# Router logits of a mixture-of-experts layer taken from rows before their norm

### What does this kernel compute?

```python
def ln_affine(x, g, b):
    xf = x.astype(jnp.float32)
    mu = jnp.mean(xf, -1, keepdims=True)
    var = jnp.mean(jnp.square(xf - mu), -1, keepdims=True)
    y = (xf - mu) * lax.rsqrt(var + LN_EPS) * g.astype(jnp.float32) + b.astype(jnp.float32)
    return y.astype(x.dtype)
...
    x = ln_affine(DEEPNORM_ALPHA * x + g1 * (merged @ p['w_o'][l]), p['ln1_g'][l], p['ln1_b'][l])
    h = ln_plain(x) * (1 + sc2) + sh2      # ln_plain: the norm without g and b
    y = hier_moe(h, p['w_coarse'][l], p['b_coarse'][l], p['w_fine'][l], p['b_fine'][l],
                 p['w_gate_up'][l], p['w_down'][l])
...
# hier_moe: top-1 of 4 groups by h @ w_coarse + b_coarse, then the top 2 of the 4 experts
# in the group by h @ w_fine + b_fine (20 logits per token); silu(g) * u experts, weighted sum
```

### Which lines change?

The logits of a tile are taken from `y`, the row before its first norm, in place of `x1`. The gain of the first norm is multiplied into the router weights, and its mean, root and bias become corrections of the logits, so each tile has four small corrections where it had two. TensorE turns `y` as soon as its sum is done. `y` is kept in `xr`, where the residual came in, and the next residual of that buffer is loaded after the norm. The product with the router weights has the 20 weight columns (padded to 32) as its stationary side and the turned tile as the moving side, and writes the eight steps to four column groups of 32; ScalarE copies the four partial sums, and one product with a 0/1 matrix adds them and turns them back. The second root of a tile and the first root of the next are taken by one chain on two columns (`rsqrt`; below). The `h2` rows of the last two tiles are finished after `mask`. Two more small loads come ahead of the loads of shift and scale. The two tables that routing needs are counted on the same semaphore as these loads.

```diff
...
-        mod_c = sb("shift2_scale2_rows", [4 * KD, P], F32, s4b)
-        w_rm = sb("router_weights_modulated", [P, KD, 4, NR], F32, s4b)
-        l_row = sb("logit_rows", [P, 4, NR], F32, s4b)
+        mod_c = sb("shift2_scale2_ln1_rows", [6 * KD, P], F32, s4b)
+        w_rm = sb("router_weights_modulated", [P, KD, 8, NR], F32, s4b)
+        w_ra = sb("router_weights_padded", [P, KD, 2, 32], F32, s4b)
+        l_parts = sb("logit_parts", [P, P], F32, s4b)
+        pick_l = sb("logit_pick", [P, NR], F32, s4b)
+        l_row = sb("logit_rows", [P, 8, NR], F32, s4b)
         y_sum = sb("y_sums", [P, NT, 3], F32, s4b)
...
 
 
         tail_no, n = {}, N_PJ + 4 * NT
+
+        def tail(*key):
+            tail_no[key] = N_PJ + 4 * NT + len(tail_no)
+
         for tt in range(NT):
-            tail_no["wo", tt, 0] = n
-            n += 1
+            tail("wo", tt, 0)
             if tt >= 2:
-                tail_no["L", tt - 2] = n
-                n += 1
-            tail_no["wo", tt, 1] = n
-            n += 1
+                tail("L", tt - 2)
+            tail("wo", tt, 1)
             if tt < 2:
-                tail_no["rows" if tt else "columns"] = n
-                n += 1
-        tail_no["L", NT - 2], tail_no["L", NT - 1] = n, n + 1
-        n += 2
+                tail("rows" if tt else "columns")
+            if tt:
+                tail("parts", tt - 1)
...
             def load_x(tt):
                 if tt >= 2:
-                    sp.wait_ge(ya_done, tt - 1)
+                    sp.wait_ge(x1_done, tt - 1)
+                    sp.wait_ge(tr_ready, TR_H + tt - 1)
                 src = t["x_prompt"][0] if tt == PROMPT else t["x_sample"][0, tt * P:(tt + 1) * P]
                 sp.dma_start(xr[:, tt % 2], src).then_inc(x4_in[tt % 2], 16)
...
             def square_row(tt, layer):
 
                 act.wait_ge(row_sum, 2 * tt + layer + 1)
-                act.activation(rows[:, tt], yb[:, tt % 2], ACT.Square, bias=row_m[:, tt, layer:layer + 1],
+                act.activation(rows[:, tt], (yb if layer else xr)[:, tt % 2], ACT.Square, bias=row_m[:, tt, layer:layer + 1],
                                accum_out=row_q[:, tt, layer:layer + 1]).then_inc(row_sq, 1)
 
             def copy_turned(tt):
                 n = TR_H + tt
                 act.wait_ge(tr_ready, n + 1)
                 if tt:
-                    act.wait_ge(pj_ready, tail_no["L", tt - 1] + 1)
+                    act.wait_ge(pj_ready, tail_no["parts", tt - 1] + 1)
                 act.copy(h2t[:].rearrange("p k q -> p (k q)"), turned(n)[:]).then_inc(tr_free[n % 2], 1)
+
+            def copy_parts(tt):
+                n = tail_no["parts", tt]
+                act.wait_ge(pj_ready, n + 1)
+                act.copy(l_parts[:], bank(n)[:, 0:P]).then_inc(pj_free[n % 4], 1)
 
             for tt in range(NT):
                 if tt:
                     copy_turned(tt - 1)
+                    copy_parts(tt - 1)
                 square_row(tt, 0)
+                if tt == NT - 1:
+                    copy_turned(tt)
+                    copy_parts(tt)
                 square_row(tt, 1)
-            copy_turned(NT - 1)
 
             act.wait_ge(exp_in, 1)
...
             rest_merged(NT - 1)
             split_lo(NB - 1)
 
-            def root(tt, layer):
-                c = slice(layer, layer + 1)
-                dve.wait_ge(row_sq, 2 * tt + layer + 1)
-                link(dve.tensor_scalar(va4[:], row_q[:, tt, c], 1.0 / D, EPS, ALU.mult, ALU.add))
-                rsqrt_column(dve, link, row_r[:, tt, c], va4[:], hf4[:], sh4[:])
+            row_qf, row_rf = [x[:].rearrange("p t i -> p (t i)") for x in (row_q, row_r)]
+
+            def roots(begin, end):
+
+                n = end - begin
+                dve.wait_ge(row_sq, end)
+                link(dve.tensor_scalar(va4[:, 0:n], row_qf[:, begin:end], 1.0 / D, EPS, ALU.mult, ALU.add))
+                if n == 1:
+                    rsqrt_column(dve, link, row_rf[:, begin:end], va4[:, 0:1], hf4[:, 0:1], sh4[:, 0:1])
+                else:
+                    rsqrt(dve, link, row_rf[:, begin:end], va4[:, 0:n], hf4[:, 0:n], sh4[:, 0:n])
 
             def first_sum(tt):
                 cnd = 0 if tt == PROMPT else 1
-                y = yb[:, tt % 2]
+                y = xr[:, tt % 2]
                 if tt >= 2:
                     dve.wait_ge(x1_st[tt % 2], 16 * (tt // 2))
-                    dve.wait_ge(tr_ready, TR_H + tt - 1)
                 for h in range(2):
                     n = tail_no["wo", tt, h]
                     dve.wait_ge(pj_ready, n + 1)
                     c = slice(h * CW, (h + 1) * CW)
-                    dve.tensor_tensor(y[:, c], bank(n), bc[:, cnd, 0, c], ALU.mult).then_inc(pj_free[n % 4], 1)
+                    dve.tensor_tensor(yb[:, tt % 2, c], bank(n), bc[:, cnd, 0, c], ALU.mult).then_inc(pj_free[n % 4], 1)
                     dve.wait_ge(pj_free[n % 4], n // 4 + 1)
                     if h == 0:
                         dve.wait_ge(x4_in[tt % 2], 16 * (tt // 2 + 1))
-                    last = dve.scalar_tensor_tensor(y[:, c], xr[:, tt % 2, c], ALPHA, y[:, c], ALU.mult, ALU.add,
+                    last = dve.scalar_tensor_tensor(y[:, c], y[:, c], ALPHA, yb[:, tt % 2, c], ALU.mult, ALU.add,
                                                     accum_out=y_sum[:, tt, h:h + 1])
                 last.then_inc(ya_done, 1)
             def first_norm(tt):
                 y = yb[:, tt % 2]
-                root(tt, 0)
-                link(dve.scalar_tensor_tensor(y, y, row_m[:, tt, 0:1], ln1[:, 0], ALU.add, ALU.mult))
+                link(dve.scalar_tensor_tensor(y, xr[:, tt % 2], row_m[:, tt, 0:1], ln1[:, 0], ALU.add, ALU.mult))
                 dve.scalar_tensor_tensor(y, y, row_r[:, tt, 0:1], ln1[:, 1], ALU.mult, ALU.add,
                                          accum_out=y_sum[:, tt, 2:3]).then_inc(x1_done, 1)
...
             def modulate_router():
 
-                n = tail_no["columns"]
+                n = tail_no["columns",]
                 dve.wait_ge(pj_ready, n + 1)
                 cols = bank(n)[:, 0:4 * KD].rearrange("p (c m k) -> p k c m", c=2, m=2)
+                gain, bias = [over(bank(n)[:, q * KD:(q + 1) * KD], 2, [P, KD, NR]) for q in (4, 5)]
                 for i in range(4):
                     last = dve.scalar_tensor_tensor(w_rm[:, :, i], over(cols[:, :, i % 2, 1 - i // 2], 2, [P, KD, NR]), 0.0 if i >= 2 else 1.0,
                                                     w_rt[:], ALU.add, ALU.mult)
+                link(last)
+                for c in range(2):
+                    dve.tensor_tensor(w_rm[:, :, 4 + c], w_rm[:, :, c], gain, ALU.mult)
+                    dve.tensor_tensor(w_ra[:, :, c, 0:NR], w_rm[:, :, c], gain, ALU.mult)
+                    last = dve.tensor_tensor(w_rm[:, :, 6 + c], w_rm[:, :, c], bias, ALU.mult)
                 last.then_inc(pj_free[n % 4], 1)
 
             def take_rows():
 
-                n = tail_no["rows"]
+                n = tail_no["rows",]
                 dve.wait_ge(pj_ready, n + 1)
-                both = bank(n)[:, 0:4 * NR].rearrange("p (i e) -> p i e", e=NR)
-                link(dve.tensor_copy(l_row[:, 0:2], both[:, 0:2]))
-                dve.tensor_tensor(l_row[:, 2:4], both[:, 2:4], over(b_rt[:], 1, [P, 2, NR]), ALU.add).then_inc(pj_free[n % 4], 1)
+                sums = bank(n)[:, 0:8 * NR].rearrange("p (i e) -> p i e", e=NR)
+                link(dve.tensor_copy(l_row[:], sums))
+                dve.tensor_tensor(l_row[:, 2:4], sums[:, 2:4], over(b_rt[:], 1, [P, 2, NR]), ALU.add).then_inc(pj_free[n % 4], 1)
                 dve.wait_ge(pj_free[n % 4], n // 4 + 1)
 
-            def take_logits(tt):
+            def take_first(tt):
                 cnd = 0 if tt == PROMPT else 1
                 n = tail_no["L", tt]
                 dve.wait_ge(pj_ready, n + 1)
-                dve.scalar_tensor_tensor(logit[:, tt], l_row[:, cnd], row_m[:, tt, 1:2], bank(n)[:, 0:NR],
+                dve.scalar_tensor_tensor(logit[:, tt], l_row[:, 4 + cnd], row_m[:, tt, 0:1], bank(n)[:, 0:NR],
                                          ALU.mult, ALU.add).then_inc(pj_free[n % 4], 1)
                 dve.wait_ge(pj_free[n % 4], n // 4 + 1)
+                link(dve.scalar_tensor_tensor(logit[:, tt], logit[:, tt], row_r[:, tt, 0:1], l_row[:, 6 + cnd],
+                                              ALU.mult, ALU.add))
+                link(dve.scalar_tensor_tensor(logit[:, tt], l_row[:, cnd], row_m[:, tt, 1:2], logit[:, tt],
+                                              ALU.mult, ALU.add))
+
+            def take_second(tt):
+                cnd = 0 if tt == PROMPT else 1
                 link(dve.scalar_tensor_tensor(logit[:, tt], logit[:, tt], row_r[:, tt, 1:2], l_row[:, 2 + cnd],
                                               ALU.mult, ALU.add))
 
             dve.wait_ge(words_set, 4)
```

(110 more changed lines are left out.)

### Where does the old version spend its time?

The page is one execution under the profiler, slowest core; times in us unless marked ns, Lnnn a source line. Parts: engine busy times, 40 slices in busy tenths (PEclk is TensorE's granted clock), DMA queues, the critical chain, the costliest instruction groups (busy, mean ns, idle before and its releaser), DMA issues.

```text
span 1337.0 us, 20516 instructions
## 1 busy us (share of the span) xinstructions
PE 1245.2 (93%) x6711; PEld 1009.0 (75%) x6711; DVE 947.0 (71%) x1714; ACT 654.6 (49%) x1043; POOL 204.5 (15%) x313
## 2 busy tenths in 40 slices
PE   7999999999999899998998999994799999999994
PEld 4677777778888788887886778783688888888862
DVE  5665522839451787888786534688999999999957
ACT  1522223222222677776773312323477878787733
POOL 0023231022132000011111000101111111111211
PEclk9999999999999899999999999995799999999997
DMA  9987665572646688633003543636999999999945
GB/s 345 281 290 244 213 228 196 174 244 49 212 146 183 167 223 207 176 112 114 25 21 110 167 152 106 208 142 241 324 375 368 369 386 387 391 388 377 376 179 126
DMA packets 150721, 301.57 MB, mean 226 GB/s; under 512 B 20508, under 2 KB 31324, under 8 KB 150648
## 3 DMA queue, kind: packets, MB, share of 16 engines
q1 hardware_dynamic: 122808, 233.24, 51.1%
q0 software_dynamic: 21920, 62.13, 14.9%
q10 hardware_dynamic: 5920, 5.24, 1.3%
HBM read 259.24 MB, written 53.38 MB: 234 GB/s over the span
## 4 chain that ended last, share of the span: by engine, by line
PE 78%; DVE 9%; DMA 6%; issue 2%; SPq 2%; ACT 1%; POOL 1%; DVEq 0%; POOLq 0%; ACTq 0%
PE psum_pair L1790 8%; PE psum_pair L1792 8%; PE psum_pair L1791 8%; PE psum_pair L1890 6%; PE psum_pair L2074 5%; PE psum_pair L2075 5%; PE psum_pair L2076 5%; PE psum_pair L1957 4%; PE psum_pair L1959 3%; PE psum_pair L1958 3%; PE psum_pair L1901 3%; PE psum_pair L1916 3%; DMA k_bundle<-k_transposed 3%; PE psum_pair L2090 3%; PE psum_pair L2091 3%; PE psum_pair L2089 3%
## 5 line engine op out<-in xcount | busy, mean ns | idle before, releaser
L1790 PE MATMUL psum_pair<-w_parts,h_hi 128*128 128x512 f32 x520 | 206.6, 397 | 3.0 <-DVE h_lo L1298 3.0
L1792 PE MATMUL psum_pair<-w_parts,h_lo 128*128 128x512 f32 x520 | 203.4, 391 | 0.0
L1791 PE MATMUL psum_pair<-w_parts,h_hi 128*128 128x512 f32 x520 | 203.2, 391 | 0.0
L1149 DVE TENSOR_TENSOR w_parts<-w_raw,w_parts 128x1024 fp32r<-128x1024 f32 x72 | 83.3, 1219 | 97.3 <-ACT w_parts L863 96.8
L1003 ACT ACTIVATE p_unnormed<-psum_pair,minus_max 128x640 f32<-128x640 f32 (+1 forms) x160 | 113.4, 711 | 72.1 <-DVE minus_max L1376 70.8
L1890 PE MATMUL psum_pair<-k_bundle,q_bundle 128*128 128x512 f32 (+1 forms) x576 | 123.5, 342 | 17.4 <-ACT p_unnormed L1003 10.2
L1376 DVE TENSOR_REDUCE minus_max<-psum_pair 128x1 f32<-128x640 f32 (+1 forms) x160 | 111.8, 716 | 37.0 <-PE psum_pair L1890 34.7
L1890 PEld LDWEIGHTS psum_pair<-k_bundle,q_bundle 128*128 128x128 f32 x576 | 88.7, 194 | 37.9 <-issue 21.5
L1790 PEld LDWEIGHTS psum_pair<-w_parts,h_hi 128*128 128x128 f32 x520 | 98.0, 189 | 25.0 <-issue 5.6
L1792 PEld LDWEIGHTS psum_pair<-w_parts,h_lo 128*128 128x128 f32 x520 | 98.0, 189 | 21.1
L1791 PEld LDWEIGHTS psum_pair<-w_parts,h_hi 128*128 128x128 f32 x520 | 98.2, 189 | 19.6
(11 more groups left out here) (357 smaller groups left out, 2620.1 us busy)
## 6 DMA issues: line engine op xcount, KB each, us to landing
w_raw<-in_w_gate_up SPq DMA_DIRECT2D x76, 512.0 KB, 8.7
w_raw_c<-in_w_gate_up SPq DMA_DIRECT2D x72, 512.0 KB
w_raw_b<-in_w_down SPq DMA_DIRECT2D x72, 512.0 KB
w_raw<-in_w_in SPq DMA_DIRECT2D x52, 512.0 KB, 10.7
ada_raw<-in_w_ada SPq DMA_DIRECT2D x32, 512.0 KB, 8.0
k_bundle<-k_transposed SPq DMA_DIRECT2D x28, 384.0 KB, 8.7
q_transposed<-turned_staging POOLq DMA_DIRECT2D x40, 256.0 KB, 6.5
ada_raw_early<-in_w_ada SPq DMA_DIRECT2D x16, 512.0 KB, 8.9
```

The source lines that it names most:

```text
L1149: dve.tensor_tensor(w_parts[b % 2][:, 1, c], w_raw[:, c], w_parts[b % 2][:, 0, c].bitcast(F32), ALU.subtract).then_inc(lo_done, 1)
L1790: pe.matmul(out, a_hi, hi, start=kk == 0, stop=False)
L1791: pe.matmul(out, a_hi, lo, start=False, stop=False)
L1792: return pe.matmul(out, a_lo, hi, start=False, stop=kk == KD - 1)
```

### How long did it take before?

| quantity | value |
| --- | --- |
| time, median of 3 runs | 1335.85 us (1333.58 to 1336.28) |
| the profiled execution: its own time, and its span | 1339.39 us, 1337.0 us |
| TensorE busy, of the span | 1245.2 us (93%) |
| VectorE busy | 947.0 us (71%) |
| ScalarE busy | 654.6 us (49%) |
| the chain that ended last | TensorE 78%, VectorE 9%, DMA 6% |
| 890 to 905.4 us of the span (end of the `w_o` products): TensorE, VectorE busy | 15.40 of 15.40 us, 12.97 us |
| 905.4 to 926.4 us (to the expert mask): TensorE, VectorE busy | 8.41 of 21.00 us, 18.81 us |
| 1000 to 1300 us (expert loop): TensorE, VectorE busy | 296.70 of 300.00 us, 268.36 us |

### What happened to the run time?

About level: a run takes 0.50% more time than it did.

The changed kernel took 1341.30 us (median of 6 runs, 1340.48 to 1344.88) against 1335.82 us (median of 6, 1333.46 to 1336.40) for the kernel before: a ratio of 1.0050, 95% interval 1.0036 to 1.0064. It is slower by about 5.5 us, outside the range that was given.

The account below looks back on a forecast made before the run. TensorE was taken to set the pace up to 905.38 us, then VectorE's summed work: routing +1.8 us, with 0.8 us gained in the products +1.0 us, passed on by the expert loop; 1336.9 us, range 1333.6 to 1339.8.

Parts of the forecast that it names:

- The end of the products: Last w_o products, up to 905.38 us: three later periods about 0.7 us shorter each; 0.8 us gained taken in all.
- The added loads: Two loads ahead of TensorE's 1.78 us wait for shift and scale: they lengthen it by about 1 us.
- The roots of two tiles in one chain: VectorE after 905.38 us: paired chain, estimated 2.5 us, waits about 1.4 us for the square; single roots 3.8 us; nothing gained.
- The end of routing: VectorE's work after the products: six extra corrections add 1.6 us; end moves by +1.8 us, +1.0 us with the products' gain.
- The expert loop passes it on: Expert products after routing: 296.70 of 300 us TensorE, so the +1.0 us at the end of routing is passed on.
- The strongest way to a slower end: In the products: column groups do not overlap and the first tile's extra work is never caught up: 1339.5 us.

### Why was the prediction wrong?

The main cause of the loss is a wait for a PSUM bank. PSUM is the memory that TensorE writes its products to, and the jobs of this stage take four banks of it in turn. The added job (partial logits) moved the second half of the third tile's `w_o` product onto the bank that holds the summed router weights, and VectorE copies those out only behind the second tile's first norm and the `h2` rows of the first tile. TensorE stood still for 3.37 us there, and ran some eight products behind it at 1.2 GHz, 0.43 us apart instead of 0.23, which is 1.6 us more. Together that is 5.0 us, and with the copy moved up, and nothing else, the third tile's second half came 5.12 us sooner and the time fell from 1341.3 us to 1335.2 us, a ratio to the kernel before of 0.9991 (0.9970 to 1.0012). With the copy left late, but the partial logits and the weight sums exchanged in TensorE's order, so that another bank is wanted there, the time was 1335.65 us (1.0014, 0.9995 to 1.0034). The kernel before, with nothing but its banks shifted by one place (by one product of 20 columns that takes a bank), went from 1334.6 to 1340.0 us, a ratio of 1.0038 (1.0019 to 1.0057). The wait, with the slower clock behind it, costs what the change lost.

Point by point:

- **The end of the products, forecast 0.8 us sooner: this step failed.** The forecast counted the work of TensorE and VectorE between tiles. It took the three later periods, each from one tile's second half to the next, as 0.7 us shorter, and set a wait for two more loads, about 1 us longer, against that: 1.1 us, of which it kept 0.8 us. Two of the periods were shorter: 12.85 and 12.84 us, for 13.67 and 13.68 us. The first went from 15.37 to 19.90 us. A wait for a bank was no term of the sum: TensorE's work was counted, but not which bank each job would now fall on and who frees it. In the changed kernel the products ended 4.0 us later (59.73 against 55.72 us, counted from the product at the start of the stage with which TensorE turns the rows of shift and scale), and 4.8 us later with the longer wait ahead of that point. With the weight sums copied early the first period was 14.79 us, and the products ended 1.1 us sooner by the same count, 0.6 us sooner with the wait: near the forecast.
- **The added loads, forecast to cost about 1 us:** right in kind. The wait for shift and scale was 2.58 us in the changed kernel and 2.10 to 2.29 us in the three kernels with the change but without the wait for the bank, for 1.78 us before. These are single traces, and the kernel before with its banks shifted, without these loads, showed 1.94 us.
- **The roots of two tiles in one chain, forecast no gain:** right. From the start of the mean to the norm the last tile took 3.98 us (909.29 to 913.27), and 4.07 us before. The shorter chain is eaten by a wait of 1.38 us for the square, which one of the two single chains used to hide.
- **The end of routing, forecast 1.8 us longer:** right. From VectorE's start on the last half to the first expert product it was 42.86 us, for 40.94 us before: 1.92 us more. The terms named in the forecast add up to 1.6 us, the extra corrections; VectorE's wait of 0.39 us for the last tile's logits, which was no term, is about the rest. The expert mask came 0.73 us sooner by that count, and the `h2` rows moved behind it took that back: with two of the three steps that stand there put back ahead of the mask, the mask came 2.62 us later and the first expert product at the same time to 0.02 us.
- **The expert loop passes it on:** right. From the first expert product to the end of the span it was 390.68 us before and 389.71 us after, and 389.6 to 391.2 us in the other four kernels.
- **The strongest way to a slower end** had the side right and the cause wrong. It needed column groups that do not overlap and extra work at the first tile that is never caught up. The groups do overlap: eight products of a 128-column tile (16 passes) took 0.64 us in four groups. By the 0.23 us of a product with 512 columns, 16 passes of 128 columns one after another would take an estimated 0.9 us; the old form took 1.86 to 2.05 us at the full clock. The extra work at the first tile is caught up: counted from the turning of shift and scale, the second tile's second half came 1.1 us later than before, and the last half, with the weight sums copied early, 1.1 us sooner. With the bank wait gone no loss is measured.

Without the bank wait the forecast of about 1 us slower is consistent with what was measured, 1335.2 us against 1334.6 us, but the interval of that ratio, -4.0 to +1.6 us, is too wide to confirm it. The change itself is then neither a gain nor a loss that these runs can see: what it takes from TensorE in the products, VectorE pays back in corrections behind them.

The Trainium skill, "Perfetto Trace Analysis", section "Matmuls", asks that independent products rotate through different PSUM banks, so that copying one out overlaps the next group's products. This case shows a condition on it: in a rotation of four, kept to strictly, TensorE waited 3.37 us, because the result of one job is copied out late. The Trainium skill, "TensorE: Matmul & The Clock Gate", section "Part 3: Packing small matmuls — row/col tiling", says that products placed in different tiles of the array can run at the same time; the 0.64 us above agrees.

### What carries over to other kernels?

When a change adds a job to a rotation of buffers, write down the job that each later one now has to wait for, above all where the order is not yet steady: the first tiles, with their one-time jobs. The copy of the weight sums was about as late in the kernel before, and cost nothing there, because the next job for that bank came 3.3 us later still. So copy one-time results out where the engine is idle anyway. Moving rows from one side of the expert mask to the other bought nothing here, because VectorE, which makes them, had no idle time on either side, and what came behind the mask waited for VectorE again.

### What did the runs show of the hardware?

After the wait of 3.37 us the clock did not fall at once in the changed kernel: five products ran 0.23 to 0.33 us apart, and only then, with TensorE busy, came about 3 us at 1.2 GHz (granted clock 0.50 over 876.2 to 879.4). After the like wait of 3.20 us in the kernel before with its banks shifted, the slow products began with the first one and lasted about 5.5 us (0.50 over 872.7 to 878.2). The same cause cost 5.1 us to the third tile's second half in the one kernel and 6.2 us in the other, and by the spacing of the products about 1.0 us of the difference is this.

The clock fell after shorter waits too, and not each time. TensorE waits once for shift and scale, ahead of the second tile's products, for 1.78 to 2.58 us. In five of the six traces some eight products behind that wait ran 0.43 us apart. In the sixth, where the wait was 2.10 us, between the others, none did, and the granted clock was 1.00 over the 5.4 us that followed. Why it stayed up there is open.

A second reuse of a bank cost almost nothing. The last tile's partial logits waited 7.18 us in the changed kernel for a bank that VectorE frees with the first correction of the third tile's logits, but VectorE was busy with other work for nearly all of that, and stood idle only 0.39 us for the last tile's logits.
